# A hybrid decoder block on eight cores: x in 4 KB rows, its squares on two engines, parameter transfers moved between weight tiles

## Chip, cores and metric

One Trainium2 chip; the program runs on all 8 cores, each on its own share of the rows. The time is the device time in microseconds of the slowest core.

## The reference

One decoder layer: an RMS-normalised input feeds a differential attention and a diagonal state-space branch; both are gated, mixed and followed by a squared-ReLU MLP.

```python
h = rmsnorm(x, g_mix)
q, k, v, u, gate_a, gate_s = jnp.split(h @ w_in, SPLITS, axis=-1)
attn = diff_attention(q, k, v, rel_bias, lam, subln_g, lam_init)
y = s5_ssm(u, a_re, a_im, log_dt, b_re, b_im, c_re, c_im, d_skip)
z_val, z_gate = jnp.split(jax.nn.gelu(y) @ w_glu, 2, axis=-1)
mixed = jax.nn.sigmoid(gate_a) * attn + jax.nn.sigmoid(gate_s) * z_val * jax.nn.sigmoid(z_gate)
x = x + mixed @ w_out
x = x + jnp.square(jax.nn.relu(rmsnorm(x, g_mlp) @ w1)) @ w2
return rmsnorm(x, g_final)
```

x is 512 x 1024 in float32. lam is made from the four lambda vectors. Each core produces 64 of the 512 output rows.

## The kernel before, in words

All weights lie in memory as 124 units of 128 x 1024 float32 (512 KB each, one 4 KB row per partition), in the order in which TensorE uses them. SyncE's queue issues nearly every transfer, in an order written out by hand. Units 0 to 35 go into a ring of eight tiles (raw); unit u may be issued when unit u - 8 is used. Later units (u from 36) go into 42 other places as these come free, with at most eight in flight; some of them are taken from the ring order early (one late unit after each of units 8 to 16). The queue's waits are in load_unit: four of the late places are the tile xh, and they wait for four, and then for all eight, of the z products (L374 and L376).

The start: ScalarE's queue loads ssm_rates and the lambdas. SyncE's queue loads x as four token tiles of 128 rows (L332), each into two halves of a tile [P, 2, TOK, 512], so in 2 KB rows; then cols (the gains, L333), units 0 and 1, the eight parameter transfers of load_params (L341), and units 2, 3, ... (L348). ScalarE squares and sums each tile (L482) and takes a root (L486); VectorE takes the reciprocal (L763) and scales the tile in place (L765); TensorE transposes it (L1173) into eight PSUM banks. ScalarE and VectorE copy the banks out with the gain as hT (L505, L769). Meanwhile 40 transposes of the identity run on TensorE (L1164). VectorE works on the state-space parameters and the lambda products (L736, L739) before its first scaling.

Then TensorE's work: twelve units in the pattern one SSM input unit (L1191 and L1188, all 512 tokens) and two query units (L1213, own 64 tokens); rb and oneh give the bias row after unit 0 (L1232). Eight heads follow, each with a unit of keys (L1244, units 12, 15, ...), two gate units and the scores; VectorE's table work, bbd and cbd need b_nat and c_nat; mask is added to the biases on GpSimd (L449); gsub scales the gate in set_ga. Then the z products (z_tile, L1157 to L1159), values, the output projection (x_own is added at its seed, L1354) and the MLP, whose 64 units are used at L1213 and L1384.

Of the kernel before, what the change touches and what calls it, by code (L numbers as in the profile page):

```python
# [26 lines left out]
P = 128  # L27
# [55 lines left out]
WARM_START, WARM_OUT, WARM_H2 = 40, 6, 10  # L83
# [18 lines left out]
def build(nc, x, units, ssm_rates, ssm_bc, cols_of, sub_gain, lambdas, rel_bias, onehot, key_mask, g_final, out):  # L102
# [51 lines left out]
    xh = sb("xh", [P, 2, TOK, D_MODEL // 2])  # L154
# [22 lines left out]
    def late_places(name, places, offset):  # L177
        t = sb(f"late_{name}", [P, places, 1024], offset=offset)
        return [t[:, i, :] for i in range(places)]

    free_p, bbd_p, bbT_p, bb_p, decay_p, e1_p, lam_p, cbd_p, raw_p, qd_p, pk_p, xh_p, xhi_p, whi_p, zt_p = (
# [3 lines left out]
         ("pk", "Pm", 0, 1), ("xh", "xh", 0, 4), ("xhi", "lam_T", 8192, 2), ("whi", "u_sb", 0, 2), ("zt", "hT", 0, 4)))  # L185
    raw_p = raw_p[U_LATE % RING:] + raw_p[:U_LATE % RING]
    late = (free_p + bbd_p + bbT_p + bb_p + decay_p + raw_p[0:2] + e1_p + raw_p[2:3] + lam_p + cbd_p + raw_p[3:]
# [14 lines left out]
    c_nat = sb("c_nat", [P, 2, PAIRS, SSM_GROUP], offset=at["u_own"])  # L202
    em = sb("em", [P, 2, 1024], offset=at["lam_T"] + 8192)
# [9 lines left out]
    xh_lo = sb("xh_lo", [P, 2, TOK, D_MODEL // 2], F32R, offset=at["xh"])  # L213
# [27 lines left out]
    x_squared = sem("x_squared"); x_rt = sem("x_rt"); x_rstd = sem("x_rstd"); x_scaled = sem("x_scaled")  # L241
# [44 lines left out]
    def raw_of(u):  # L286
        return raw[:, u % RING, :] if u < U_LATE else late[LATE_ORDER[u - U_LATE]]
# [42 lines left out]
    def _(sp):  # L330
        for t in range(TOK):
            sp.dma_start(xh[:, :, t, :], x[P * t:P * t + P, :].rearrange("p (h c) -> p h c", h=2)).then_inc(x_in[t], 16)  # L332
        sp.dma_start(cols[:, :], cols_of).then_inc(cols_in, 16)  # L333

        def load_params():
            for src, dst, done in ((rel_bias, rb[:, :], rel_in), (onehot, oneh[:, :], rel_in),
                                   (x[SEQ - OWN:, 0:512], x_own[0:OWN, :], x_own_in), (x[SEQ - OWN:, 512:], x_own[OWN:P, :], x_own_in),
                                   (ssm_bc[:, 0:2], b_nat[:, :, :, :], bc_in), (ssm_bc[:, 2:4], c_nat[:, :, :, :], bc_in),
                                   (bass.AP(sub_gain.tensor, 0, [[0, P], [1, V_DIM]]), gsub[:, :], gsub_in),
                                   (bass.AP(key_mask.tensor, 0, [[0, P], [1, SEQ]]), mask[:, :], mask_in)):  # L340
                sp.dma_start(dst, src).then_inc(done, 16)  # L341

        def load_unit(u):
# [35 lines left out]
            sp.dma_start(late[place], units[u]).then_inc(late_in[n % LATE_FLIGHTS], 16)  # L379
# [11 lines left out]
        for u in range(U_LATE):  # L391
            load_unit(u)
            if u == 1:
                load_params()
# [28 lines left out]
    def _(pool):  # L423
# [33 lines left out]
        def split_xh(tiles):  # L457

            for t in tiles:
                pool.wait_ge(xh_hi_done, t + 1)  # L460
                TT(xh_lo[:, :, t, :], xh[:, :, t, :], xh_hi[:, t, :].bitcast(F32).rearrange("p (h c) -> p h c", h=2), ALU.subtract).then_inc(xh_lo_done, 1)  # L461
# [8 lines left out]
    def _(act):  # L470
        COPY = ACT.Identity

        for src, dst, done in ((ssm_rates, prm[:, 0:3, :], rates_in),
                               (bass.AP(lambdas.tensor, 0, [[0, P], [1, 4 * HEAD_DIM]]),
# [3 lines left out]
        def square_x(t):  # L478
            act.wait_ge(x_in[t], 16)
            if t:  # L480
                act.wait_ge(x_squared, t)
            nc.scalar.activation(junk[:, :].rearrange("p (h c) -> p h c", h=2), xh[:, :, t, :], ACT.Square, accum_out=ms[:, 0, t:t + 1]).then_inc(x_squared, 1)  # L482

        def root_x(t):
            act.wait_ge(x_squared, t + 1)
# [12 lines left out]
        for t in range(TOK):  # L498
            square_x(t)
            root_x(t)  # L500

# [1048 lines left out]
```

## Time and profile before

| | us |
|---|---|
| median of 3 runs | 276.51 |
| lowest, highest | 275.36, 279.3 |
| time of the profiled execution | 276.51 |
| span of its slowest core (core 7) | 274.6 |
| span of its fastest core (core 1) | 268.1 |

The span is measured from the first to the last instruction of a core. The difference between the profiled execution's time and the slowest span lies outside the instructions. Windows and times in the rows are counted from a core's own first instruction.

### The profile page before, as it was taken

The page shows a single profiled execution, that of the slowest core. Times are in us where ns is not written, and L with a number is a line of the kernel's source. Part 1 is how long each engine was busy: PE and PEld are TensorE (multiplying, and loading weights), DVE is VectorE, ACT ScalarE, POOL GpSimd, SP SyncE. Part 2 cuts the span into 40 slices and gives each one's busy share as a digit, 9 for nine tenths or more (in the row PEclk, how much of TensorE's full clock was granted, in tenths as well). Part 3 has the DMA queues.
Part 4 walks back from the last instruction along what each step waited for, and adds up shares of the span by engine and source line. Part 5 has one row for each costly group of instructions (what it writes and reads, how often), then busy time and mean ns, then how long its engine had stood idle before and what let it go on. Part 6 is the DMA issues. An engine that isn't in the chain of part 4 may idle for free.

```text
span 274.6 us, 4146 instructions; the slowest of 8 cores (268.1 to 274.6 us)
## 1 busy us (share of the span) xinstructions
PE 258.5 (94%) x1610; PEld 144.4 (53%) x1610; DVE 122.0 (44%) x306; ACT 64.9 (24%) x133; POOL 28.2 (10%) x35
## 2 busy tenths in 40 slices
PE   7687899999999999999999999999899999999972
PEld 7542244445668465455464568789456565433210
DVE  0667999980200898898946531111212122200001
ACT  4872000142721112342064331121221110000002
POOL 7000000001001101034607000000000000000000
PEclk9999599999999999999999999999999999999999
DMA  5998999859996347685779999924999999999991
GB/s 117 345 166 181 339 336 338 281 142 300 295 318 242 115 155 202 178 295 195 239 207 326 314 335 329 355 88 128 288 323 330 323 356 347 340 302 328 325 323 44
DMA packets 22347, 72.02 MB, mean 262 GB/s; under 512 B 3096, under 2 KB 3352, under 8 KB 22328
## 3 DMA queue, kind: packets, MB, share of 16 engines
q1 hardware_dynamic: 21696, 70.82, 80.9%
q10 hardware_dynamic: 632, 0.94, 1.5%
q8 instruction: 13, 0.21, 0.3%
q14 instruction: 6, 0.05, 0.1%
HBM read 70.83 MB, written 0.92 MB: 261 GB/s over the span
## 4 chain that ended last, share of the span: by engine, by line
PE 57%; DMA 34%; SPq 6%; issue 1%; ACT 1%; DVE 0%
PE ps L1244 20%; PE ps L1213 10%; DMA raw<-units 7%; PE ps L1188 6%; DMA late_bbd<-units 5%; DMA late_whi<-units 5%; DMA late_zt<-units 5%; DMA late_pk<-units 5%; DMA late_free<-units 5%; DMA late_lam<-units 4%; PE ps L1257 3%; PE ps L1157 3%; PE ps L1159 3%; PE ps L1158 3%; PE ps L1191 3%; PE ps L1269 3%
## 5 line engine op out<-in xcount | busy, mean ns | idle before, releaser
L1244 PE MATMUL ps<-hT,raw 128*128 128x512 f32 x128 | 56.3, 593 | 0.0
L1244 PEld LDWEIGHTS ps<-hT,raw 128*128 128x128 f32 x128 | 24.2, 190 | 30.5 <-issue 30.5
L1213 PE MATMUL ps<-raw,hT 128*64 128x256 f32 x192 | 24.7, 397 | 2.6 <-DMA raw<-units 2.6
L449 POOL TENSOR_TENSOR bias<-bias,mask 128x512 f32<-128x512 f32 x8 | 11.8, 1476 | 122.7 <-DMA bias<-frow_dram 122.7
L1188 PE MATMUL ps<-raw,hT 128*128 128x512 f32 x48 | 21.7, 601 | 0.0
L1213 PEld LDWEIGHTS ps<-raw,hT 128*64 128x64 f32 x192 | 12.8, 140 | 11.6 <-issue 3.2
L852 DVE CUSTOM_DVE_ANT_0 Pm<-ps,bias 128x512 f32<-128x512 f32 x8 | 5.5, 685 | 27.3 <-PE ps L1257 27.3
L511 ACT ACTIVATE tmp<-ps 128x256 f32<-128x256 f32 x12 | 4.5, 386 | 49.4 <-PE ps L1213 45.4
L1188 PEld LDWEIGHTS ps<-raw,hT 128*128 128x128 f32 x48 | 8.8, 190 | 13.6 <-issue 12.8
L1134 DVE SCALAR_TENSOR_TENSOR fr<-ps,x_rs 128x256 f32<-128x256 f32 x8 | 3.4, 425 | 23.8 <-PE ps L1222 23.8
L1145 DVE TENSOR_TENSOR result<-ps,gfin 128x512 f32<-128x512 f32 x1 | 0.7, 692 | 29.8 <-ACT x_sq L702 29.8
L540 ACT ACTIVATE kT<-ps 128x512 f32<-128x512 f32 x8 | 4.8, 598 | 36.5 <-PE ps L1244 36.5
L1157 PE MATMUL ps<-wT_hi,xh_hi 128*128 128x512 f32 x32 | 13.0, 406 | 0.0
L1159 PE MATMUL ps<-wT_hi,xh_lo 128*128 128x512 f32 x32 | 12.5, 390 | 0.0
L1158 PE MATMUL ps<-wT_lo,xh_hi 128*128 128x512 f32 x32 | 12.5, 389 | 0.0
L1097 DVE TENSOR_SCALAR ZT<-ps,cols 128x512 f32<-128x512 f32 x4 | 3.0, 750 | 20.2 <-PE ps L1159 20.2
L544 ACT ACTIVATE Pm<-Pm,mx 128x512 f32<-128x512 f32 x8 | 5.8, 720 | 25.4 <-DVE mx L856 25.4
L461 POOL TENSOR_TENSOR xh_lo<-xh,xh_hi 128x1024 fp32r<-128x1024 f32 x4 | 11.3, 2834 | 0.0
L1164 PE MATMUL ps<-ident 128*128 128x128 f32 x56 | 9.2, 337 | 1.8 <-POOL ident L436 1.8
L1269 PEld LDWEIGHTS ps<-combine,Pm 128*128 128x128 f32 x64 | 8.3, 191 | 3.7 <-issue 3.1
L1164 PEld LDWEIGHTS ps<-ident 128*128 128x128 f32 x56 | 8.6, 180 | 2.6 <-POOL ident L436 1.8
L1191 PE MATMUL ps<-raw,hT 128*64 128x512 f32 x32 | 9.4, 715 | 0.4 <-DMA raw<-units 0.3
(301 smaller groups left out, 405.6 us busy)
## 6 DMA issues: line engine op xcount, KB each, us to landing
raw<-units SPq DMA_DIRECT2D x36, 512.0 KB, 10.2
late_free<-units SPq DMA_DIRECT2D x26, 512.0 KB, 12.5
late_raw<-units SPq DMA_DIRECT2D x16, 512.0 KB, 11.5
late_lam<-units SPq DMA_DIRECT2D x8, 512.0 KB, 10.3
late_xh<-units SPq DMA_DIRECT2D x8, 512.0 KB, 9.5
xh<-x SPq DMA_DIRECT2D x4, 512.0 KB, 8.3
bias<-frow_dram SPq DMA_DIRECT2D x32, 64.0 KB, 3.1
late_e<-units SPq DMA_DIRECT2D x4, 512.0 KB, 9.3
```

Source lines behind the costliest of these rows:

```text
L449: nc.gpsimd.tensor_tensor(bias[:, h % 2, :], bias[:, h % 2, :], mask[:, :], ALU.add).then_inc(bias_masked, 1)
L461: TT(xh_lo[:, :, t, :], xh[:, :, t, :], xh_hi[:, t, :].bitcast(F32).rearrange("p (h c) -> p h c", h=2), ALU.subtract).then_inc(xh_lo_done, 1)
L1157: MM(dst, a_hi, b_hi, start=start, stop=False)
L1158: MM(dst, a_hi, b_lo, start=False, stop=False)
L1159: return MM(dst, a_lo, b_hi, start=False, stop=stop)
L1164: nc.tensor.transpose(ps[:, 1, 0:P], ident[:, :], ident[:, :])
L1188: mm = MM(ps[:, B_SSM + t, :], hT[:, k, WIN * t - OWN:WIN * t + OWN], w_in, start=(k == 0), stop=(k == KT - 1))
L1191: MM(ps[OWN * e:OWN * e + OWN, B_SSM, :], hT[:, k, first:first + OWN], w_in, start=(k == 0), stop=(k == KT - 1), tile_position=(0, OWN * e))
L1213: mm = MM(ps[OWN * e:OWN * e + OWN, group_bank(g), 0:256].rearrange("p (n v) -> p n v", v=P), rows[:, k, :], columns[:, :, e, :], start=(i ...
L1244: mm = MM(ps[:, B_K, :], raw_of(u)[:, c], hT[:, k, :], start=(k == 0), stop=(k == KT - 1))
L1257: MM(ps[:, B_ATT, :], q_diag[:, h, :], kT[:, :], start=True, stop=True).then_inc(score_ready, 1)
L1269: mm = MM(turned_w(h)[:, t, :], Pm[:, P * t:P * t + P], combine[:, :], start=True, stop=True)
```

## The change

x goes into one tile [P, TOK, 1024], so that a row is one piece of 4 KB. cols moves from SyncE's queue to ScalarE's, between the rates and the lambdas. load_params is taken apart: rb and oneh follow unit 1, b_nat and c_nat unit 3, mask and gsub unit 11, x_own unit 22. ScalarE squares tiles 0 and 2, VectorE tiles 1 and 3 with one fused multiply-and-sum each. The lambda products stand behind the scalings on VectorE, and the scaling of gsub moves into set_ga. The transposes of the identity ahead of x are 36, with two more ahead of each of tiles 1 to 3. The four late places in xh are each two half rows of two token tiles, so the units that go there are written in 2 KB rows; all other units keep 4 KB.

```diff
-WARM_START, WARM_OUT, WARM_H2 = 40, 6, 10
+WARM_START, WARM_X, WARM_OUT, WARM_H2 = 36, 2, 6, 10
-    xh = sb("xh", [P, 2, TOK, D_MODEL // 2])
+    xh = sb("xh", [P, TOK, D_MODEL])
+    xh_p = [xh[:, 2 * (j % 2):2 * (j % 2) + 2, 512 * (j // 2):512 * (j // 2) + 512] for j in range(4)]
+    junk2 = sb("junk2", [P, 1024], offset=at["wT"] + 4096)
         for t in range(TOK):
-            sp.dma_start(xh[:, :, t, :], x[P * t:P * t + P, :].rearrange("p (h c) -> p h c", h=2)).then_inc(x_in[t], 16)
-        sp.dma_start(cols[:, :], cols_of).then_inc(cols_in, 16)
+            sp.dma_start(xh[:, t, :], x[P * t:P * t + P, :]).then_inc(x_in[t], 16)
...
+            if place in range(L_XH, L_XHI):
+                src = src.rearrange("p (h c) -> p h c", h=2)
...
             if u == 1:
-                load_params()
+                load_rows()
+            if u == 3:
+                load_bc()
+            if u == 11:
+                load_masks()
+            if u == K_UNIT[3] + 1:
+                load_x_own()
...
         for src, dst, done in ((ssm_rates, prm[:, 0:3, :], rates_in),
+                               (cols_of, cols[:, :], cols_in),
...
         def root_x(t):
-            act.wait_ge(x_squared, t + 1)
+            if t % 2:
+                act.wait_ge(x_squared_dve, t // 2 + 1)
+            else:
+                act.wait_ge(x_squared, t // 2 + 1)
...
-        for t in range(TOK):
+        for t in (0, 2):
             square_x(t)
             root_x(t)
+            root_x(t + 1)
...
+        def square_x(t):
+            dve.wait_ge(x_in[t], 16)
+            if t > 1:
+                dve.wait_ge(x_squared_dve, 1)
+            nc.vector.tensor_tensor_reduce(out=junk2[:, :], in0=xh[:, t, :], in1=xh[:, t, :], scale=1.0, scalar=0.0,
+                                           op0=ALU.mult, op1=ALU.add, accum_out=ms[:, 0, t:t + 1]).then_inc(x_squared_dve, 1)
...
+        square_x(1)
+        scale_x(0)
+        scale_x(1)
+        square_x(3)
+        scale_x(2)
+        scale_x(3)
+        dve.wait_ge(lam_in, 16)
+        for j in range(2):
+            link(TT(lamv[:, j, 0, :], lamv[:, j, 0, :], lamv[:, j, 1, :], ALU.mult))
...
         for t in range(TOK):
+            if t:
+                keep_warm(WARM_X, t)
             pe.wait_ge(x_scaled, t + 1)
```

## Rows read from the trace of the kernel before

**Rows 1.** The page's slices of the span, in tenths busy: TensorE

```profile
PE   7687899999999999999999999999899999999972
```

**Rows 2.** The chain that ended last, core 7: start us, us, what

```profile
12.61 17.95 DMA raw<-units
...
187.02 0.33 SPq L379
```

**Rows 3.** The waits of SyncE's queue: us in total, times, longest

```profile
SPq L376 <- PE ps L1159: 10.0, 1, 10.0
```

**Rows 4.** Spans and granted clocks by core

```profile
core 5: 270.7 us, clock 0.989
...
core 7: 274.6 us, clock 0.985
```

**Rows 5.** Timeline of TensorE, core 7: start us, us, operation [idle before]

```profile
16.27 1.94 PE L1191 MATMUL ps<-raw,hT 128*64 128x512 f32 x8 [0.17 <-ACT hT L505]
...
28.36 1.97 PE L1213 MATMUL ps<-raw,hT 128*64 128x256 f32 x8 [2.62 <-DMA raw<-units]
30.60 3.68 PE L1191 MATMUL ps<-raw,hT 128*64 128x512 f32 x8 [0.26 <-DMA raw<-units]
```

**Rows 6.** Core 5: the first unit in the timeline, the chain after z

```profile
17.67 1.94 PE L1191 MATMUL ps<-raw,hT 128*64 128x512 f32 x8 [0.17 <-ACT hT L505]
...
182.96 0.33 SPq L379
```

**Rows 7.** Core 7: stretch, us, PE, PEld, DVE, ACT, POOL, PEclk, DMA share, GB/s

```profile
30.60:34.20 3.60, 3.60 (x8) 0.77 (x8) 3.46 (x33) 0.00 (x0) 0.00 (x0) 0.50 1.02 362
```

**Rows 8.** Timeline of SyncE's queue, core 7

```profile
11.41 0.67 SPq L341 DMA_DIRECT2D mask<-key_mask  x1
12.13 12.17 SPq L348 DMA_DIRECT2D raw<-units  x7
```

**Rows 9.** Stretches, one of core 7 and one of core 1

```profile
20.00:22.00 2.00, 2.00 (x6) 0.91 (x5) 0.82 (x8) 1.99 (x4) 0.00 (x0) 1.00 0.84 49
...
20.00:24.00 4.00, 4.00 (x11) 1.57 (x10) 2.13 (x18) 2.48 (x4) 0.00 (x0) 1.00 1.01 354
```

**Rows 10.** Stretches of the start: three of core 7, then core 6

```profile
0.00:4.00 4.00, 2.17 (x10) 2.18 (x11) 0.26 (x2) 2.07 (x5) 3.35 (x21) 1.00 0.34 89
4.00:8.00 4.00, 4.00 (x26) 4.00 (x25) 0.30 (x2) 1.27 (x3) 1.86 (x3) 1.00 0.80 203
8.00:12.00 4.00, 2.06 (x18) 1.58 (x17) 3.28 (x14) 3.93 (x8) 0.00 (x0) 1.00 1.00 349
...
6.00:8.00 2.00, 1.86 (x18) 1.62 (x15) 0.00 (x0) 0.00 (x0) 0.00 (x0) 1.00 0.54 119
```

**Rows 11.** Core 2's unit 12: its issue, issue to landing, its use

```profile
L348 SPq DMA_DIRECT2D raw<-units x1: 508/508/508, 35.1 to 35.1; - x1
...
DMA to landing us min/median/max: 16.0/16.0/16.0
...
53.90 7.13 PE L1244 MATMUL ps<-hT,raw 128*128 128x512 f32 x16
```

**Rows 12.** VectorE, core 7: lambda products (timeline), a 128x1024 multiply (groups by form)

```profile
7.70 0.36 DVE L736 TENSOR_TENSOR lamv<-lamv 128x64 f32<-128x64 f32 x2 [4.14 <-DMA lamv<-lambdas]
...
L889 DVE TENSOR_TENSOR em<-lam_t,pw 128x1024 f32<-128x1024 f32 x1 | 1.2, 1226 | 0.0
```

**Rows 13.** Timeline, core 7: tile 3's square and scaling, VectorE's hT

```profile
12.50 1.06 ACT L482 ACTIVATE junk<-xh 128x1024 f32<-128x1024 f32 x1
...
14.21 0.75 DVE L765 TENSOR_SCALAR xh<-xh,rstd 128x1024 f32<-128x1024 f32 x1
...
15.57 2.72 DVE L769 TENSOR_SCALAR hT<-ps,cols 128x512 f32<-128x512 f32 x4 [0.61 <-PE ps L1173]
```

**Rows 14.** Timeline of ScalarE, core 0: the last square

```profile
14.27 1.06 ACT L482 ACTIVATE junk<-xh 128x1024 f32<-128x1024 f32 x1 [0.21 <-DMA xh<-x]
```

**Rows 15.** A stretch of core 6

```profile
12.00:14.00 2.00, 2.00 (x10) 1.97 (x11) 0.96 (x3) 1.93 (x7) 0.00 (x0) 0.50 0.91 287
```

More of the change, by code:

```diff
@@ L178, in late_places @@
         t = sb(f"late_{name}", [P, places, 1024], offset=offset)
[L179 to L181 removed]
+        return [t[:, i, :].rearrange("p (h c) -> p h c", h=2) for i in range(places)]
+    free_p, bbd_p, bbT_p, bb_p, decay_p, e1_p, lam_p, cbd_p, raw_p, qd_p, pk_p, xhi_p, whi_p, zt_p = (
         late_places(name, places, at[first] + skip) for name, first, skip, places in
@@ L286, in raw_of @@
     def raw_of(u):
-        return raw[:, u % RING, :] if u < U_LATE else late[LATE_ORDER[u - U_LATE]]
+        return raw[:, u % RING, :].rearrange("p (h c) -> p h c", h=2) if u < U_LATE else late[LATE_ORDER[u - U_LATE]]
     def hT_ready(eng, k):
@@ L331, in _, with load_rows, load_bc, load_masks @@
         for t in range(TOK):
-            sp.dma_start(xh[:, :, t, :], x[P * t:P * t + P, :].rearrange("p (h c) -> p h c", h=2)).then_inc(x_in[t], 16)
-        sp.dma_start(cols[:, :], cols_of).then_inc(cols_in, 16)
[L335 to L341, printed above, removed]
+            sp.dma_start(xh[:, t, :], x[P * t:P * t + P, :]).then_inc(x_in[t], 16)
+        def load_rows():
+            for src, dst in ((rel_bias, rb[:, :]), (onehot, oneh[:, :])):
+                sp.dma_start(dst, src).then_inc(rel_in, 16)
+        def load_bc():
+            sp.dma_start(b_nat[:, :, :, :], ssm_bc[:, 0:2]).then_inc(bc_in, 16)
+            sp.dma_start(c_nat[:, :, :, :], ssm_bc[:, 2:4]).then_inc(bc_in, 16)
+        def load_masks():
+            sp.dma_start(mask[:, :], bass.AP(key_mask.tensor, 0, [[0, P], [1, SEQ]])).then_inc(mask_in, 16)
+            sp.dma_start(gsub[:, :], bass.AP(sub_gain.tensor, 0, [[0, P], [1, V_DIM]])).then_inc(gsub_in, 16)
+        def load_x_own():
+            for e in range(2):
+                sp.dma_start(x_own[OWN * e:OWN * e + OWN, :], x[SEQ - OWN:, 512 * e:512 * e + 512]).then_inc(x_own_in, 16)
         def load_unit(u):
@@ L378, in load_unit @@
                 sp.wait_ge(unit_used, U_OUT)
-            sp.dma_start(late[place], units[u]).then_inc(late_in[n % LATE_FLIGHTS], 16)
+            dst, src = late[place], units[u]
+            if place in range(L_XH, L_XHI):
+                src = src.rearrange("p (h c) -> p h c", h=2)
+            else:
+                dst = dst.rearrange("p h c -> p (h c)")
+            sp.dma_start(dst, src).then_inc(late_in[n % LATE_FLIGHTS], 16)
         def load_bias(h):
@@ L758, in _, with scale_x @@
         STT(out=row(ABS), in0=row(RED), scalar=-1.0, in1=row(RED), op0=ALU.mult, op1=ALU.max).then_inc(args_ready, 1)
-        for t in range(TOK):
+        def square_x(t):
[4 more added lines that the diff above has]
+                                           op0=ALU.mult, op1=ALU.add, accum_out=ms[:, 0, t:t + 1]).then_inc(x_squared_dve, 1)
+        def scale_x(t):
             dve.wait_ge(x_rt, t + 1)
@@ L1038, in set_ga @@
         def set_ga():
+            dve.wait_ge(gsub_in, 16)
+            TS(gsub[:, :], gsub[:, :], (1.0 - LAM_INIT) * 0.5, None, ALU.mult).then_inc(gsub_ready, 1)
             dve.wait_ge(gsub_ready, 1)
```

51 lines of the change are left out of this document (25 added, 26 removed).

## The prediction

> **What bounds the kernel now.** The page's slices first: TensorE is busy nearly throughout [rows 1], so a share of busy time says little. The chain that ended last says which engine counts when. On core 7 it runs through the transfer queue and a transfer of 17.95 us until 30.6, through TensorE until 187.0, and then through transfers into the late buffers until 268, with a short tail [rows 2]. The hand-over at 187.0 matters most: the queue's own waits show it standing 10.0 us for the last z product [rows 3], so the last, transfer-bound part cannot begin before TensorE has come through. Nothing cushions a delay in the first 30 us: every microsecond there reaches the end.
>
> Then the cores. Core 7 has 274.6 us and the next slowest 270.7, and the kernel's time is the slowest core's [rows 4]. Core 7 starts its first weight unit before core 5 does (16.27 against 17.67 us), yet leaves the z products later (187.02 against 182.96) [rows 2, 5, 6]. It takes 170.8 us where core 5 takes 165.3: 5.5 us more. TensorE's timeline holds the reason [rows 5]: it stood 2.62 us for unit 2 and 0.26 us for unit 3, and unit 3's first eight matmuls, behind that pause, took 3.68 us instead of 1.94. In that stretch the granted clock is 0.50, the 1.2 GHz level [rows 7]. That is 2.9 us of waiting and 1.7 us in this one group; its neighbours share the rest.
>
> Why unit 2 is late stands in the queue's timeline [rows 8]: x, cols, units 0 and 1, then eight parameter transfers with mask as the last, and only at 12.13 us unit 2. On core 7 gsub and mask move badly: 49 GB/s between 20 and 22 us with the DMA engines 84% busy, where core 1 moves 354 GB/s from 20 to 24 [rows 9].
>
> **The change, part by part.**
>
> *Parameters between weight tiles.* Units 0 to 3 now have only rb and oneh (81 KB) among them; about 1 MB of parameters leaves the way of unit 2. Its transfer needs x, three units and little else, 3.9 MB. Core 7 had moved 4 x 89 + 4 x 203 = 1170 KB by 8 us and then 349 GB/s [rows 10]: 8 + 2.73/0.349 = 15.8 us. The slowest engine trails the mean: x and its companions (2.25 MB) pass at 11.1 by the same rates, and the last tile's square starts at 12.50 [rows 13], so 1.4 us more, 17.2. Unit 2 is wanted at 28.36 - 2.62 = 25.7 [rows 5]: the stall goes, and with it 5.5 us on core 7. What is late next is the other cores: only 274.6 - 270.7 = 3.9 us counts [rows 4].
>
> *gsub and mask* follow unit 11 and lie ahead of unit 12, which starts the keys of head 0. The bytes ahead of unit 12 are those of before less x_own (0.25 MB, 0.75 us). Core 2's unit 12 is issued at 35.1, lands 16.0 us later at 51.1 and is used at 53.9, a cushion of 2.8 us, with the parameters already paid for [rows 11]. That cushion hides them; without it the core would lose what is missing, one for one. Behind them on the queue stand a late unit and units 12 and 13. The mask is read after head 0's bias has come, gsub's scaling moves into set_ga after head 5, b_nat and c_nat follow unit 3 and x_own unit 22, all ahead of their use. Their issues cost the queue 0.67 us each at most [rows 8], in a stretch in which it waits for TensorE: nothing.
>
> *cols* goes to ScalarE's queue, a second queue beside the first: one small issue less on SyncE, no byte less for the engines, 0. It stands ahead of the lambdas, for which VectorE waited 4.14 us until 7.70 [rows 12], before the first tile landed; so taking that wait away yields nothing on core 7. The lambda operations now stand between the last scaling and hT, 0.36 us for the products [rows 12] and as much again for the sums; 0.61 us of VectorE was idle there [rows 13]. 0.2 us is exposed.
>
> *Squares on two engines.* Before, ScalarE paces: a square each 1.5 us, and from the start of the last one to the end of its scaling 14.21 + 0.75 - 12.50 = 2.46 us [rows 13]. Core 7 is chained from a first landing near 8.0; core 0's last square waits for its tile until 14.27 [rows 14]. After, VectorE runs, in this order: square 1, scale 0, scale 1, square 3, scale 2, scale 3. A scale is 0.75 and a reciprocal with its gaps 0.2, so 0.95 [rows 13]. The fused multiply-and-sum has no row at this size. Its lower end is the one-operand form, 0.75; its upper end the two-operand multiply of 128x1024, 1.226 [rows 12], with 0.4 for reading out the sum and the waits. I take 1.3, nearest to the two-operand row. The last scaling ends at the later of (x1 landed + 2 x 1.3 + 4 x 0.95 = 6.4) and (x3 landed + 1.3 + 1.9 = 3.2). With landings as they are, this is no gain: x1 on core 7 passes 1.2 MB at 8.1, lands near 9.5 [rows 10], and 9.5 + 6.4 = 15.9 against 14.96; on core 0 it is 14.27 + 3.2 = 17.5 against 14.27 + 2.46 = 16.7. So +0.85, from +0 (squares of 0.75) to +1.6 (1.6). The split pays only if tiles land sooner.
>
> *4 KB rows.* Until 8 us core 7's engines moved 89 and 203 GB/s at 34 and 80% busy, and core 6's 119 GB/s at 54% from 6 to 8; from 8 us the same 2 KB rows run at 349 and 100% [rows 10]. So the row size does not limit a full queue. The poor start may be eight cores starting at once (gain 0) or too few bytes per row in flight (up to a doubling until 8 us: 1.17 MB more, 3.3 us sooner). I take 1.3 us, nearer to nothing, since the 349 row has the same form. The Trainium skill (DMA: Bandwidth & Descriptors, Why small descriptors are slow) puts a fixed 3 cycles on each packet beside one per 32 B; by that a 2 KB row loses 2% to a 4 KB one, and the tiles would land 0.1 us sooner. The row of the full queue agrees; the rows before it show another limit.
>
> The start in sum: squares +0.85, landings -1.3, lambdas +0.2, so -0.25. On the slow cores, which decide, more of the first 8 us is idle, so I take -0.5. Bounds: -2 and +1.8.
>
> *Warm transposes.* 36 instead of 40, then 2 between tiles, which end before the tile they wait for. The pause before tile 0 grows to about 3 us. On core 6 a pause of that kind was followed by a clock of 0.50 from 12 to 14 us [rows 15], with its first unit no slower for it. Priced at 0; upper bound +1.7, the first unit's group at the lower clock as in rows 5.
>
> *The late units in the x place*, eight of them, are now written in 2 KB rows. By rows 10 the rate is equal: 0; upper bound 5% of 8 x 1.6 us, 0.6.
>
> Total, on the profiled time. The span is 274.6, its time 276.51, which is also the median; 1.9 us lies outside. 274.6 - 3.9 (stall, up to the next core) - 0.5 (start) = 270.2, plus 1.9 is **272.1 us**, 1.6% less.
>
> **Rivals.**
>
> A, *the poor start was a matter of row size*. The tiles land about 3 us sooner; VectorE's 6.4 us chain then limits, and the start gains 2 us: 274.6 - 3.9 - 2.0 + 1.9 = 270.6. For it: engines half idle on core 6 while the queue was full. Against: 349 GB/s in the same form.
>
> B, *the start gets longer*. Landings unchanged, VectorE's chain +0.85, lambdas +0.2, 0.3 of cold clock: the stall still goes. 274.6 - 3.9 + 1.3 + 1.9 = 273.9.
>
> C, *the stall moves to unit 12* (slower than before). Ahead of unit 2 gsub and mask lost core 7 some 4 us against core 1 (2 us at 49 against 354 GB/s is 1.7 of them) [rows 9]. If they do so just ahead of unit 12, on a core with core 2's cushion of 2.8, TensorE waits there and falls to the lower clock: up to 5.5 us again, on 270.7 and B's longer start of 1.3: 277.5 + 1.9 = 279.4. It decides from the point at which unit 12 lands later than about 53 us; a landing up to 1.5 us beyond costs only itself.
>
> D, *it doesn't do what it says*: core 7 was slow in its memory, not by the order; units 2 or 3 are late again, 276.
>
> **How the numbers follow.** Forecast 0.43, A 0.23, B 0.17, C 0.12, D 0.05. The range reaches from A's side, 269.8, over B and D to 277.0, and leaves out most of C and the low tail. 2% is about what a measurement of this kernel tells from no change; it is 5.5 us, below 271.0 or above 282.0. Below 271.0 lie three quarters of A and a quarter of the forecast: 0.28. Above 282.0: the worst of C, 0.03. Between: 0.69.
>
> **What the profile after would show.** No TensorE wait for raw between 20 and 30 us and clock 1.00 there on every core; unit 2 issued near 6 us; x squares from 7 us, two on each engine, VectorE's near 1.3 us; the first unit's matmuls near 15.8 to 17.2 on all cores; spans within 3 us of each other; the z products still ending the queue's wait. Wrong would be: a wait for raw at 50 to 54 us; VectorE squares of 2 us or more; x tiles landing as late as before (B); a first unit before 15 us (A); transfers after z slower than now.

## The result: slower, 0.7%

The changed kernel takes 277.28 us in the median of 20 executions, the kernel before 275.24 in 20 beside it: a ratio of 1.0069, interval [1.0040, 1.0099]. It is a small loss where 1.6% of gain was forecast. One execution took 317.74 us. Such executions, of 298 us and more, are left out of every comparison and average below; there are few, except for 21 of 83 beside e9 to e12, and why they come stays open. The ratios, and the column "slowest within 1.5%" of the table further down, also leave out executions of a slower state, those more than 1.5% above the fastest of their kernel; these are 31 among the executions of e1 to e17, all of the kernel before.

The profiled execution took 278.11 us, with a span of 276.2. All spans of the kernel after, by core:

```profile
core 0: 271.6 us, clock 0.986
core 1: 276.2 us, clock 0.987
core 2: 273.9 us, clock 0.991
core 3: 272.6 us, clock 0.991
core 4: 275.5 us, clock 0.988
core 5: 271.1 us, clock 0.998
core 6: 272.6 us, clock 0.985
core 7: 273.2 us, clock 0.990
```

They answer to [rows 4]. Before, one core had 274.6 and the other seven at most 270.7; the mean of all eight was 270.3 and is 273.3 now. The outlier is gone, and the rest has become longer: the spans now lie 5.1 us apart, where the forecast had named 3.

**Slices and chain.** TensorE's slices after, against [rows 1]:

```profile
PE   7569999999998999999999999998999999999672
```

The pause in slices 4 and 5 (7, 8 before) has gone; slices 2 and 3 (6, 8 before) hold more idle time. The chain that ended last, core 1 (start us, us, what; some lines of it), against [rows 2]:

```profile
2.12 11.62 DMA xh<-x
...
13.77 1.23 DVE junk L785
...
15.92 1.72 PE ps L1215 x8
...
18.07 1.71 PE ps L1215 x8
19.77 1.87 PE ps L1233 x8
```

Before, the chain's first long piece was a weight transfer until 30.6. Now it is an x tile, then VectorE's square, then transposes of 1.7 us for eight: the set-up of hT is on the path.

**The stall is gone.** TensorE's timeline, core 1, against [rows 5] (L1233 and L1230 are the first unit, the 16 of L1255 are units 1 and 2, the second L1233 is unit 3):

```profile
19.70 1.94 PE L1233 MATMUL ps<-raw,hT 128*64 128x512 f32 x8
21.57 5.42 PE L1230 MATMUL ps<-raw,hT 128*128 128x512 f32 x12
...
28.09 1.95 PE L1255 MATMUL ps<-raw,hT 128*64 128x256 f32 x16
29.86 1.89 PE L1233 MATMUL ps<-raw,hT 128*64 128x512 f32 x8
```

No bracket names raw, on any core between 20 and 34 us. SyncE's queue on the same core, against [rows 8]; the last line is units 2 and 3, issued from 5.86 on, where unit 2 had gone out at 12.13:

```profile
4.14 1.68 SPq L338 DMA_DIRECT2D oneh<-onehot  x1
5.86 2.80 SPq L357 DMA_DIRECT2D raw<-units  x2
```

And the stretch of core 7 in which gsub and mask had crawled at 49 GB/s [rows 9], now 358 GB/s (columns as in rows 7):

```profile
20.00:22.00 2.00, 2.00 (x9) 0.71 (x6) 1.60 (x6) 1.97 (x4) 0.00 (x0) 1.00 0.97 358
```

The last z product still releases the queue, as in [rows 3]; core 1's waits:

```profile
SPq L385 <- PE ps L1199: 9.6, 1, 9.6
```

**The start is longer.** The first unit begins at 18.82 us in the mean of the eight cores (17.16 to 20.60), before at 17.02 (16.27 to 18.05). Core 1, VectorE's timeline, against [rows 12, 13] (L785 the square of tiles 1 and 3, L792 scalings, L802 and L805 the lambdas):

```profile
7.83 1.23 DVE L785 CUSTOM_DVE_ANT_0 junk<-xh 128x1024 f32<-128x1024 f32 x1 [0.69 <-DMA xh<-x]
...
13.77 1.23 DVE L785 CUSTOM_DVE_ANT_0 junk<-xh 128x1024 f32<-128x1024 f32 x1 [2.98 <-DMA xh<-x]
...
15.11 0.75 DVE L792 TENSOR_SCALAR xh<-xh,rstd 128x1024 f32<-128x1024 f32 x1
...
15.97 0.75 DVE L792 TENSOR_SCALAR xh<-xh,rstd 128x1024 f32<-128x1024 f32 x1
16.64 0.35 DVE L802 TENSOR_TENSOR lamv<-lamv 128x64 f32<-128x64 f32 x2
17.03 0.34 DVE L805 TENSOR_REDUCE nlam<-lamv 128x1 f32<-128x64 f32 x2
18.60 2.73 DVE L809 TENSOR_SCALAR hT<-ps,cols 128x512 f32<-128x512 f32 x4 [1.23 <-PE ps L1215]
```

Tile 1 is there at 7.8, tile 3 only at 13.77, after VectorE has stood 2.98 us for it. A stretch of the same core between the two tells what the engines did:

```profile
8.00:10.00 2.00, 0.01 (x1) 0.02 (x1) 1.97 (x5) 0.36 (x2) 0.00 (x0) 1.00 0.97 65
```

The DMA engines are 97% busy and move 65 GB/s. Core 1 is the worst here: the eight cores move 192 GB/s in the mean, the other seven 122 to 347. Then TensorE, the tile transposes (L1215) and the warm ones (L1204):

```profile
9.99 1.09 PE L1215 MATMUL ps<-ident,xh 128*128 128x128 f32 x8 [2.00 <-DVE xh L792]
10.91 0.38 PE L1204 MATMUL ps<-ident 128*128 128x128 f32 x2
11.13 1.04 PE L1215 MATMUL ps<-ident,xh 128*128 128x128 f32 x8
12.01 0.38 PE L1204 MATMUL ps<-ident 128*128 128x128 f32 x2
15.92 1.72 PE L1215 MATMUL ps<-ident,xh 128*128 128x128 f32 x8 [3.53 <-DVE xh L792]
17.43 0.63 PE L1204 MATMUL ps<-ident 128*128 128x128 f32 x2
17.86 1.91 PE L1215 MATMUL ps<-ident,xh 128*128 128x128 f32 x8
```

After 3.53 us of idling the same eight transposes take 1.72 and 1.91 us instead of 1.04; the granted clock is 0.56 from 16 to 18 us and 0.59 from 18 to 20, mostly the 1.2 GHz level. Two scalings end within 0.86 us of each other, so tile 3's transposes also stand behind those of tile 2.

Averaged over the cores of the two profiles: tile 3 lands 0.4 us later (13.06 to 13.46), the last square starts 0.4 later (13.15 to 13.56), the last scaling 0.9 later (14.85 to 15.76), the first unit 1.8 later. And the part from the queue's release by z to the end grew from 87.66 to 88.97 us. So 1.8 and 1.3 us are the 3 us; the part between is 165.6 in both, as core 7's stall of 5.5 us stands in the mean of before (0.7 us for each core of eight).

### The profile page after: what moved, and what is told of

Same layout as the page of the kernel before. It is cut to its first block, busy times and chain, and to the rows that moved or that the text cites. A ratio compares the mean times of both kernels' runs of the same rounds, so it can differ in the third digit from the quotient of the medians.

```text
span 276.2 us, 4153 instructions; the slowest of 8 cores (271.1 to 276.2 us)
## 1 busy us (share of the span) xinstructions
PE 257.6 (93%) x1612; PEld 145.0 (52%) x1612; DVE 126.1 (46%) x310; ACT 62.6 (23%) x129; POOL 28.5 (10%) x35
## 2 busy tenths in 40 slices
DMA packets 22859, 72.02 MB, mean 261 GB/s; under 512 B 3096, under 2 KB 3352, under 8 KB 22840
## 4 chain that ended last, share of the span: by engine, by line
PE 62%; DMA 33%; SPq 2%; DVE 1%; issue 1%; ACT 1%
PE ps L1286 20%; PE ps L1255 11%; PE ps L1230 8%; DMA late_bbd<-units 5%; DMA late_free<-units 5%; DMA late_zt<-units 5%; DMA late_pk<-units 5%; DMA late_whi<-units 5%; DMA late_lam<-units 4%; DMA xh<-x 4%; PE ps L1299 3%; PE ps L1197 3%; PE ps L1199 3%; PE ps L1198 3%; PE ps L1311 3%; PE ps L1233 3%
## 5 line engine op out<-in xcount | busy, mean ns | idle before, releaser
L1255 PE MATMUL ps<-raw,hT 128*64 128x256 f32 x192 | 23.6, 386 | 0.0
L1230 PE MATMUL ps<-raw,hT 128*128 128x512 f32 x48 | 21.7, 601 | 0.0
L1255 PEld LDWEIGHTS ps<-raw,hT 128*64 128x64 f32 x192 | 12.6, 136 | 8.4 <-issue 2.8
L1230 PEld LDWEIGHTS ps<-raw,hT 128*128 128x128 f32 x48 | 8.8, 190 | 12.8 <-issue 12.0
L1204 PE MATMUL ps<-ident 128*128 128x128 f32 x58 | 9.7, 328 | 1.8 <-POOL ident L456 1.8
L1215 PE MATMUL ps<-ident,xh 128*128 128x128 f32 x32 | 5.8, 338 | 5.5 <-DVE xh L792 5.5
L1204 PEld LDWEIGHTS ps<-ident 128*128 128x128 f32 x58 | 8.6, 174 | 2.6 <-POOL ident L456 1.8
```

The costliest lines, as they stand in the source:

```text
L1204: nc.tensor.transpose(ps[:, 1, P * t:P * t + P], ident[:, :], ident[:, :])
L1230: mm = MM(ps[:, B_SSM + t, :], hT[:, k, WIN * t - OWN:WIN * t + OWN], w_in, start=(k == 0), stop=(k == KT - 1))
L1255: mm = MM(ps[OWN * e:OWN * e + OWN, group_bank(g), 0:256].rearrange("p (n v) -> p n v", v=P), rows[:, k, :], columns[:, :, e, :], start=(i ...
```

## The experiments

The experiments ran in five groups, each beside the kernel before on one chip: e1 to e4, e5 to e8, e9 to e12, e13 to e15, e16 and e17. The kernel before differs by 1% from group to group, so only distances to it are compared across groups. Which core is slowest is mostly luck, so the table sets a steadier measure beside the ratio: the mean span of the eight cores, averaged over the timed executions, less the same of the kernel before in that group (standard error 0.1 to 0.25 us). "Slowest" is the same for the slowest core's span (standard error 0.3 to 0.5 us); taken over the executions within 1.5%, the mean core stands 0.04 to 0.24 us higher on every line. First unit and tail (from z's release to the end) are means over the cores of one profiled execution (e7's tail without core 4, whose timeline of the queue does not show where z released it).

| run | ratio, interval | mean core | slowest | slowest within 1.5% | first unit | tail |
|---|---|---|---|---|---|---|
| e1 spread alone | 1.0006 [0.9981, 1.0032] | +0.24 | -0.33 | +0.17 | 17.07 | 87.06 |
| e2 change, lambdas ahead of cols | 1.0058 [1.0027, 1.0089] | +1.81 | +1.20 | +1.70 | 18.03 | 88.35 |
| e3 change, squares on ScalarE | 1.0039 [1.0006, 1.0073] | +1.43 | +0.66 | +1.17 | 17.89 | 88.48 |
| e4 change, x layout of before | 1.0061 [1.0027, 1.0094] | +1.71 | +1.15 | +1.66 | 19.09 | 87.44 |
| e5 the change | 1.0029 [0.9995, 1.0064] | +2.21 | +0.87 | +1.41 | 18.41 | 89.00 |
| e6 change, more warm transposes | 1.0026 [0.9988, 1.0063] | +1.57 | +0.46 | +1.00 | 18.47 | 89.23 |
| e7 before, split squares alone | 1.0027 [0.9987, 1.0067] | +0.76 | +0.50 | +1.04 | 18.50 | 88.06 |
| e8 change (see text) | 1.0030 [0.9998, 1.0063] | +2.15 | +0.85 | +1.40 | 18.83 | 89.12 |
| e9 e4 with late rows of 2 KB | 1.0088 [1.0049, 1.0127] | +2.40 | +1.70 | +2.15 | 19.27 | 88.20 |
| e10 before, cols and lambda order | 0.9999 [0.9954, 1.0044] | +0.10 | +0.19 | +0.64 | 17.76 | 87.00 |
| e11 e1, broadcast on SyncE's queue | 0.9969 [0.9934, 1.0003] | -0.79 | -1.62 | -1.18 | 16.03 | 87.68 |
| e12 change, units wait for x | 1.0022 [0.9977, 1.0067] | +1.81 | +0.71 | +1.15 | 18.54 | 87.67 |
| e13 change, broadcast on SyncE's queue | 0.9984 [0.9942, 1.0026] | +0.40 | -0.88 | +0.22 | 17.29 | 89.59 |
| e14 e13, squares on ScalarE | 0.9978 [0.9946, 1.0010] | -0.36 | -1.60 | -0.50 | 17.16 | 88.76 |
| e15 e11 again | 0.9932 [0.9889, 0.9974] | -1.18 | -2.15 | -1.06 | 16.88 | 88.49 |
| e16 e11, 50 warm transposes | 0.9966 [0.9932, 1.0000] | -1.45 | -1.90 | -0.82 | 16.99 | 88.75 |
| e17 the change | 1.0041 [1.0001, 1.0082] | +2.01 | +0.81 | +1.88 | 19.04 | 89.25 |

### What was the stall worth?

**e1_spread_only**: the kernel before, with the parameters issued, and gsub scaled, as in the change and nothing else.

```
-            if u == 1:
-                load_params()
+            if u == 1:
+                load_rows()
+            if u == 3:
+                load_bc()
+            if u == 11:
+                load_masks()
+            if u == K_UNIT[3] + 1:
+                load_x_own()
...
```

> The kernel before with the parameter transfers spread between the weight tiles and nothing else (cols stays behind x on SyncE's queue, 2 KB rows, squares on ScalarE). If the spread is the good part of the change and the start the bad one: first unit at 16.3 to 18.1 us as before, no wait for raw at units 2 and 3 on any core, time about 1.5 to 3 us under before (ratio 0.990 to 0.995). If the spread itself costs (a poorer prefetch, mask and gsub ahead of unit 12): ratio 1.00 or more with the start unchanged.

No core waits for raw at units 2 and 3, and the time is the same: 274.29 us against 274.47; the expected 1.5 to 3 us did not come. What goes is the upper end: the highest execution is 275.28, before's 277.97. The kernel before's slowest core lies on average 3.2 to 4.1 us over its mean core, those of e7 and e10, which keep its order of the parameters, 3.6 and 3.8, those with the new order 2.4 to 3.1 (e16 3.5). The stall is real in single executions, but the slowest core is at -0.33 us over all executions and +0.17 over those within 1.5%, neither clear of its standard error of 0.3, and not 3.9 us less.

**e7_split_squares_only**: the kernel before with the split squares alone.

```
-        for t in range(TOK):
+        for t in (0, 2):
             square_x(t)
             root_x(t)
+            root_x(t + 1)
...
+        square_x(1)
+        scale_x(0)
...
```

> The kernel before with the squares shared by ScalarE and VectorE and nothing else. Theory: the chain behind the last tile is 3.2 us instead of 2.46 and tile 0 waits for tile 1's square, so that the pause of TensorE grows and its clock falls: first unit 0.9 to 1.7 us later, ratio 1.003 to 1.006. Rival: ScalarE was the pace, and the split wins 0.3 to 0.7 us: ratio 0.998.

The mean core loses 0.76 us, and in the profile the first unit is 1.5 us later than before's, as expected. Stalls of 0.3 to 1.8 us at units 2 and 3 show on four cores of it. e1, which has the new order of the parameters and no split, shows none, so the order is what removes them.

### Why is the start late?

**e2_lambdas_first**: the change with the lambda broadcast ahead of cols on ScalarE's queue.

```
-                               (cols_of, cols[:, :], cols_in),
                                (bass.AP(lambdas.tensor, 0, [[0, P], [1, 4 * HEAD_DIM]]),
-                                lamv..., lam_in)):
+                                lamv..., lam_in),
+                               (cols_of, cols[:, :], cols_in)):
```

> The changed kernel with the lambdas ahead of cols on ScalarE's queue, the order of the kernel before. Theory 1, the broadcast of the lambdas was pushed by cols into the time of x tiles 2 and 3 and takes their engines (65 GB/s at 8 to 10 us on core 1): tiles 2 and 3 land 1 to 2 us sooner, first unit at 17.3 us in the mean of the cores instead of 18.6, time 1 to 1.5 us less (ratio to before about 1.002). Theory 2, the tiles are late because units 0 to 3 are issued right behind them and other cores' weight traffic takes the memory: landings and ratio unchanged, 1.007.

**e3_squares_on_act**: the change with all four squares on ScalarE again.

```
-        for t in (0, 2):
+        for t in range(TOK):
             square_x(t)
             root_x(t)
-            root_x(t + 1)
...
```

> The changed kernel with all four squares on ScalarE again. If VectorE's longer chain (3.2 us behind the last landing against 2.46) delays the first unit: 0.75 us less from the last tile's landing to the first unit, time 0.7 us less (ratio 1.004). If the chain is hidden by late tiles and the clock: no change, 1.007.

**e4_old_x_layout**: the change with x as two halves in 2 KB rows and the late units in its place in 4 KB rows, as before.

```
-    xh = sb("xh", [P, TOK, D_MODEL])
+    xh = sb("xh", [P, 2, TOK, D_MODEL // 2])
...
```

> The changed kernel with x in the old layout: x in 2 KB rows, the eight late units of the x place in 4 KB rows. Theory A, 2 KB rows of the late units slow the last part: from the z products to the end 87.7 us in the mean of the cores instead of 89.0. Theory B, 4 KB rows of x brought tile 0 sooner but not tile 3: tile 0 about 1 us later, tile 3 unchanged. Together ratio 1.002 if both hold, 1.007 if the layout has no part in it.

These three, in one group, give a mean core 0.4 to 0.8 us under the change's +2.2 (from other groups) and a time still above before's. No one of them is the whole cause. The best case of e2 and of e4 was a ratio of 1.002; both missed it. In e4 tile 0 lands 1.6 us later than in the change, tile 3 0.2 us later, and the tail is 87.44, as its two theories have it; but the first unit is no sooner (19.09). e3 agrees with e7: the split costs 0.8 us.

**e5_change_again** and **e6_more_warm** (54 transposes of the identity at the start and 8 between tiles, instead of 36 and 2):

```
-WARM_START, WARM_X, WARM_OUT, WARM_H2 = 36, 2, 6, 10
+WARM_START, WARM_X, WARM_OUT, WARM_H2 = 54, 8, 6, 10
```

> The changed kernel itself once more, so that its terms are compared with the other experiments on the mean span of the eight cores: ratio 1.007; mean span of a core about 3 us above that of before if the start (1.8 us later in the profile) and the last part (1.3 us longer) both carry over to all runs; 1.5 us above if the profile was a bad draw.

> The changed kernel with 54 transposes ahead of x instead of 36 and 8 between tiles instead of 2. If the clock that falls to the 1.2 GHz level in the longer pause ahead of tile 0 is what stretches the last tiles' transposes: the time from the last scaling's start to the first unit falls from 2.4 to 3.5 us to 2.1 on all cores, first unit 0.7 us sooner, ratio 0.0025 lower than the changed kernel. If the clock costs nothing at the start: unchanged.

e5 comes out between its two cases: the 3 us of the first profile are 2.2 us of the mean core over all executions. e6's mean core gains 0.64 us on it. From 16 to 20 us, when the change does its last transposes and the first unit, a stretch of 2 us at a clock of 0.75 or less shows on four cores in its first profile, on six in e5's and six in e17's, and on none in e6 or the kernel before (where five cores have one between 12 and 16 us). It is not the whole story: e10 has four such cores too, and a mean core of +0.10. Core 1 of e6, TensorE:

```profile
15.00 1.09 PE L1215 MATMUL ps<-ident,xh 128*128 128x128 f32 x8 [0.93 <-DVE xh L792]
15.93 1.04 PE L1204 MATMUL ps<-ident 128*128 128x128 f32 x8
16.80 1.04 PE L1215 MATMUL ps<-ident,xh 128*128 128x128 f32 x8
```

The transposes keep 1.04 us. The price stands in the same lines: tile 3 was scaled at 15.80 and its transposes begin at 16.80, behind the eight warm ones. So the first unit is no sooner; the gain lies behind it, 165.0 us from there to z, where four profiles of the change (e5, e17, e8, the first) have 165.4 to 166.3.

e5 also shows rival C in one place. Core 3, at unit 12:

```profile
58.62 1.55 PE L1286 MATMUL ps<-hT,raw 128*128 128x512 f32 x3 [1.45 <-DMA raw<-units]
```

**e8_x_rows_2k** writes the x transfers of the change as two 2 KB pieces per row.

```
-            sp.dma_start(xh[:, t, :], x[P * t:P * t + P, :])
+            sp.dma_start(xh[:, t, :].rearrange("p (h c) -> p h c", h=2), x[...].rearrange("p (h c) -> p h c", h=2))
```

> The changed kernel with its own layout (the late units of the x place in 2 KB rows) but x loaded in 2 KB pieces. If the late units' 2 KB rows lengthen the last part: from the z products to the end 88.5 to 89 us as in the changed kernel, against 87.4 in the old layout. If 4 KB rows of x help the start: first unit 0.3 to 0.8 us later than in the changed kernel, ratio 0.001 to 0.003 higher; if not, the same.

It has 22859 packets like the change, where 2 KB rows would have given 512 more: the pieces lie side by side and were moved as one. It tests nothing of row size; it is the change once more, and agrees with e5 (+2.15 and +2.21).

**e12_units_wait_for_x**: SyncE issues unit 0 only when x tile 1 has landed.

```
+        sp.wait_ge(x_in[1], 16)
```

> The change with one wait added: SyncE issues weight unit 0 only when x tile 1 has landed. Theory crowding: units issued early by all eight cores take rate from x tiles 2 and 3; with the wait those tiles land 0.5 to 1 us sooner and the first unit begins sooner than in e5 (18.4), near 17.6, with the mean core 0.8 us better than the change. Rival: the tiles are limited by the broadcast's slow packets and by the common rate of the start; then tiles 2 and 3 land as before, the units later, and the mean core is equal or up to 1 us slower than the change (+2.2 over before).

Unit 0 goes out at 7.3 to 9.1 us, where the change has it at 2.6 to 3.2. The first unit begins at 18.54, and from 8 to 10 us the cores move 199 GB/s in the mean, the change's 192. Weight units issued before tile 1 has landed are not what holds up tiles 2 and 3; at most 0.4 us of the mean core hangs on them. Units issued after that run beside tiles 2 and 3 here as well; what they cost e12 doesn't show.

### The broadcast

The lambdas are 1 KB read once for each of 128 partitions. The issue of that transfer on core 1, from issue to landing, before:

```profile
lamv<-lambdas ACTq DMA_DIRECT2D x1, 128.0 KB, 6.7
```

and after:

```profile
lamv<-lambdas ACTq DMA_DIRECT2D x1, 128.0 KB, 10.7
```

Means over the cores: 6.8 us before, 10.5 after; 7.8 in e2 (x in 4 KB rows, ahead of cols), 8.5 in e4 (2 KB rows, behind cols). Place and row size each push it later, from the time before tile 0 is there into the time of tiles 2 and 3.

The single packets of the trace show what it does there. From 8 to 10 us, over the eight cores of the change, the broadcast's 1 KB rows hold the DMA engines for 29% of the time and the 4 KB rows of SyncE's queue take 256 ns each; in e13, where the broadcast has moved away, these take 217 ns each and hold the engines for 99%. On core 1 of the change, 34 rows of the broadcast take 625 ns each, almost three times as long as a 4 KB row in e13. In the kernel before, the broadcast holds 14% from 2 to 6 us.

The GB/s of five stretches, mean of eight cores, and what is moved from 2 to 10 us:

| kernel | 2-4 | 4-6 | 6-8 | 8-10 | 10-12 | MB, 2-10 |
|---|---|---|---|---|---|---|
| before | 113 | 153 | 248 | 332 | 311 | 1.69 |
| the change | 261 | 200 | 239 | 192 | 288 | 1.79 |
| e4 | 102 | 239 | 213 | 241 | 333 | 1.59 |
| e11 | 125 | 232 | 294 | 326 | 300 | 1.95 |
| e13 | 232 | 220 | 253 | 299 | 294 | 2.01 |

The Trainium skill (DMA: Bandwidth & Descriptors, Queues, rings and completion order) says that each engine takes turns between queues, a packet at a time. If a row is a packet, as the trace has them here, a broadcast on ScalarE's queue would by that get its turns about half as often beside 4 KB rows of x as beside 2 KB rows, an estimate. The later landing with 4 KB rows (10.5 against 8.5 us) agrees in direction only.

**e10_cols_and_lambdas**: the kernel before with cols on ScalarE's queue ahead of the lambdas and the lambda operations behind the scalings.

```
-        sp.dma_start(cols[:, :], cols_of).then_inc(cols_in, 16)
...
         for src, dst, done in ((ssm_rates, prm[:, 0:3, :], rates_in),
+                               (cols_of, cols[:, :], cols_in),
...
```

> The kernel before with two edits only: cols on ScalarE's queue ahead of the lambdas, and the lambda operations of VectorE behind the scalings. Theory that the order of the lambda broadcast matters (e2): the broadcast then moves later, beside the x tiles, and its slow packets delay them; the first unit begins about 0.5 us later than before in the mean core and the mean core is 0.3 to 0.6 us slower. Rival: the cost of e2's order was chance; first unit and mean core within 0.2 us of before.

The first unit is 0.7 us later in its one profile, but the mean core is only +0.10: my expectation missed. Behind cols, but beside 2 KB rows, the broadcast lands after 8.1 us and does little harm, and neither do the lambda operations behind the scalings.

**e11_lambdas_on_sync**: e1, with the broadcast on SyncE's queue behind unit 1, cols on ScalarE's queue, and the lambda operations behind VectorE's share of hT.

```
             for src, dst in ((rel_bias, rb[:, :]), (onehot, oneh[:, :])):
                 sp.dma_start(dst, src).then_inc(rel_in, 16)
+            sp.dma_start(lamv..., bass.AP(lambdas.tensor, 0, [[0, P], [1, 4 * HEAD_DIM]])).then_inc(lam_in, 16)
...
```

> The kernel before with the parameters spread between the weight units, the lambda broadcast moved off ScalarE's queue to SyncE's behind the two first parameter transfers, cols on ScalarE's queue, and the lambda operations behind the scalings; x layout and squares as before. Theory that the broadcast's slow packets delay the x tiles: the last tiles land about 0.8 us sooner than in the kernel before, the first unit begins 0.5 to 0.8 us sooner (16.3 instead of 17.0) and the slowest core gains 1 us with the stall gone as well: ratio 0.996. Rival: the start is limited by the eight cores' traffic as such; first unit as before, ratio 1.000 to 1.001 as e1.

First unit at 16.03, mean core 1.0 us below e1's distance, slowest core -1.62 (-1.18 within 1.5%): close to the theory's numbers. The first unit of the same kernel in e15 is 16.88, so a single profile settles it to no better than 0.8 us.

**e13_change_lambdas_on_sync**: the same move within the change.

> The change with one thing moved: the lambda broadcast leaves ScalarE's queue and goes on SyncE's behind rb and oneh (behind unit 1), and the lambda products stand behind VectorE's share of hT. Theory that the broadcast beside the x tiles makes the start late: the first unit begins 1 us or more sooner than in the change (18.4 to 18.8), near 17.5, and the mean core falls from about +2.2 over the kernel before to +1.2 or less. Rival: the start is late because of the squares and the crowd of 4 KB rows, and the broadcast only mattered in the old order; then first unit within 0.3 of 18.5 and mean core +2.0 or more.

This settles most of the start. The mean core falls from +2.2 to +0.40 and the first unit comes at 17.29. Core 1, where the change moved 65 GB/s:

```profile
8.00:10.00 2.00, 0.21 (x2) 0.00 (x0) 1.56 (x4) 0.76 (x5) 0.00 (x0) 1.00 1.05 316
```

VectorE's timeline of that core: 0.31 us of waiting where it had been 2.98, though the square has the same 1.23:

```profile
11.67 1.23 DVE L786 CUSTOM_DVE_ANT_0 junk<-xh 128x1024 f32<-128x1024 f32 x1 [0.31 <-DMA xh<-x]
```

TensorE's pause is 0.87 us, and the transposes stay at the fast level:

```profile
13.82 1.09 PE L1216 MATMUL ps<-ident,xh 128*128 128x128 f32 x8 [0.87 <-DVE xh L793]
14.75 0.38 PE L1205 MATMUL ps<-ident 128*128 128x128 f32 x2
14.97 1.04 PE L1216 MATMUL ps<-ident,xh 128*128 128x128 f32 x8
```

The edit also takes 0.7 us of lambda operations out from ahead of VectorE's hT. In the change they were covered: on core 1 they had ended at 17.37 and hT began at 18.60, behind the transposes, and on every core VectorE stood 0.18 to 1.48 us for these. Rival C shows in small here: cores 1 and 3 wait 0.36 and 0.51 us at unit 12.

**e14_and_squares_on_act** (e13 and e3 together) and **e15_e11_again**:

> As e13, and all four squares on ScalarE: against e11 only the 4 KB rows of x, the late units in 2 KB rows and the transposes between tiles (36 + 2 each instead of 40) are left of the change. Theory that what is left costs in the part after z: first unit near 16.7, tail about 0.8 us longer than e11's 87.7, mean core about 0.8 us over e11. Rival: with broadcast and squares taken out nothing of the change costs, and 4 KB rows bring x sooner; then the mean core is at or below e11's (-0.8 against the kernel before).

> The kernel of e11 once more, beside e13 and e14 on the same chip: parameters spread, lambda broadcast on SyncE's queue behind rb and oneh, cols on ScalarE's queue, x layout and squares as before. If e11's gain was real: ratio 0.997, mean core 0.8 us and slowest core 1.6 us below the kernel before, first unit near 16. If it was a draw: ratio 1.000 to 1.001 as e1.

e14 is 0.76 us under e13: the split squares for the third time (0.76, 0.78 from e3 against e5, 0.76). e15's mean core is 0.8 us under e14's, which is the price of what is left of the change: x in 4 KB rows, the late units in 2 KB rows, the transposes between tiles. The two profiles don't say where it lies: their tails are 0.3 us apart (88.76 and 88.49), not the 0.8 expected.

### The late rows

**e9_late_rows_2k**: e4 with the eight late units in x's place in 2 KB rows.

```
-    xh_p = late_places("xh", 4, at["xh"])
+    xh_halves = sb("late_xh", [P, 8, 512], offset=at["xh"])
+    xh_p = [xh_halves[:, 4 * (j // 2) + j % 2:4 * (j // 2) + j % 2 + 3:2, :] for j in range(4)]
```

> The change with x loaded as before (2 KB rows), and with the eight late weight units that land in x's place still written in two 2 KB pieces per partition, as the change does; against e4 only the shape of those eight writes differs. Theory late rows: they cost transfer time in the last, transfer-bound part. The part from the z products to the end then takes about 88.5 us in the mean core (e4 had 87.4), and the mean core is 1.1 us slower than e4's distance to the kernel before (+1.7), so +2.8. Rival: the row shape costs nothing late; then tail and distance are e4's, 87.4 and +1.7 within 0.4, and the longer tails of the change come from something else.

Tail 88.20 against e4's 87.44, mean core +2.40 against +1.71, in different groups; both differences are under the 1.1 us expected. The 10 us behind the queue's release, on a core of e4 whose release is at 183.02:

```profile
183.00:193.00 10.00, 9.22 (x139) 7.67 (x141) 2.25 (x7) 2.44 (x11) 0.00 (x0) 1.00 0.89 313
```

and on one of e9 with its release at 183.05:

```profile
183.00:193.00 10.00, 9.22 (x138) 7.70 (x140) 2.23 (x7) 2.45 (x11) 0.00 (x0) 1.00 0.86 281
```

Single cores scatter. The means of eight do not overlap: the eleven profiles with 2 KB late rows lie at 242 to 259 GB/s in these 10 us (mean 251), the eight with 4 KB rows (before, e1, e4, e7, e10, e11, e15, e16) at 270 to 285 (277). 26 GB/s over 10 us is 0.26 MB, 0.8 us at the 325 GB/s that follow. Tails say 88.8 against 87.8 in the mean of the same profiles, and 0.5 to 1.2 us within each group. Single tails do not always follow: e12's, with 2 KB late rows, is 87.67, as long as e11's with 4 KB.

### A last check

**e16_e11_50_warm** (`WARM_START` 50 instead of 40 in e11) and **e17_change_third**, on one chip:

> The kernel of e11 with 50 transposes of the identity at the start instead of 40 (they last about 1.5 us longer). In e11 and e15 seven of sixteen cores had a granted clock near 0.50 somewhere between 12 and 20 us; each such core loses up to 1 us. Theory that the pause before the x transposes is what lowers the clock: hardly any core falls, the part from the first unit to z is near 164.9 on undisturbed cores and the mean core gains 0.2 to 0.4 us over e11 (which was 0.8 to 1.2 below the kernel before). Rival: the pauses between the tiles lower it, or the longer row of transposes delays the x transposes; then it is equal to e11 or 0.3 us slower.

> The change itself beside e16 on the same chip, for a direct comparison with the version built on e11. If the accounts so far hold: mean core 2.2 us over the kernel before and slowest core 0.9 over (ratio 1.003 to 1.005), 3 us and 2.5 us over e16. If the first difference was a draw of the chip, ratio 1.000 or less.

e16 is as good as e11 and e15 (mean core -1.45, theirs -0.79 and -1.18), but three of its cores still fall to the lower clock between 16 and 20 us, after pauses of 2.5 to 3.6 us between the transposes of tiles 1 and 2: the longer first row of transposes doesn't keep them from it. Against the change on the same chip e16 takes 275.63 to 278.22 us, 0.9% less. e11's kernel, with or without the longer row, stands at 0.9969, 0.9932 and 0.9966 against the kernel before; the first interval just includes 1 and the third ends there. The change itself, measured four times, lies at 1.0069, 1.0029, 1.0030 (e8) and 1.0041: its loss is 0.3 to 0.7%.

## Why the prediction was wrong

**The stall: right mechanism, wrong size.** "The stall goes, and with it 5.5 us on core 7", of which 3.9 counted. It did go, at units 2 and 3 on every core. But the term of 3.9 us measured one profiled execution in which one core stood out. The kernel's time is the slowest core's in every execution, and e1 shows what removing the stall gives there: -0.33 us over all executions, +0.17 over those within 1.5%, no change in the time. This is the term that failed by most, by 3.6 us or more. Its lower end was wrong too: it let the slowest core come down to the next slowest of that one execution, 270.7, which lies 1.1 us over the mean of before without the stall (269.6). A kernel without the stall has its slowest core 2.4 to 3.5 us over its mean.

**The start: -0.5 forecast, +1.8 measured.** Rival B had the sign of the start (+1.3), though with the stall's 3.9 us it too came to a gain, 273.9. Its signs are the ones that came: x tiles landing as late as before, and a first unit at 17.16 to 20.60 where 15.8 to 17.2 was named. The terms:

- *Landings*, forecast -1.3. The last square starts 0.4 us later. With the 4 KB rows the rate is higher where rival A put it, 261 for 113 GB/s between 2 and 4 us; that is 0.3 MB. The broadcast takes it back: 332 to 192 GB/s between 8 and 10 us, again 0.3 MB. The step that failed is the one on cols and the lambdas, priced as "no byte less for the engines, 0" and "taking that wait away yields nothing": I asked who waits for the lambdas, not whom the broadcast keeps waiting. e13 puts that at 1.8 us of the mean core against e5, 1.6 against e17.
- *Squares*, forecast +0.85 at unchanged landings: 0.76 to 0.78 by e7, e3 and e14. VectorE's square took 1.23 us with 0.08 for the read-out, against 1.3 taken. Right.
- *Lambda operations*, forecast +0.2: nothing in the change's profile, where VectorE waits for transposes behind them on all eight cores.
- *Warm transposes*, priced at 0 with a bound of 1.7: 0.64 us of the mean core is what more of them give back (e6, 54 and 8); what 36 and 2 cost against the 40 of before no run shows. On a core that falls, 0.7 to 0.9 for each eight transposes. I took the 0.50 of [rows 15] as harmless since core 6's first unit was no slower. It fell there at tile 0, with three tiles still to come; in the change the long pause is before tiles 2 and 3, and the low clock reaches what is on the path.

**The late rows, priced at 0 with a bound of 0.6:** 0.7 to 0.8 us (e9 against e4, and the rates of the 19 profiles). The rate of [rows 10] held for a queue filled with x at the start; it did not carry over to the 10 us after z, where the rate falls by 9%. By the rule that the prediction cites from the Trainium skill (DMA: Bandwidth & Descriptors, Why small descriptors are slow) it would be 2%, an estimate; the measurement decides.

**gsub and mask hidden before unit 12:** mostly right. In the profile after no core waits there. In e5 one waits 1.45 us and in e13 two wait 0.36 and 0.51, so core 2's cushion of 2.8 us [rows 11] is not every core's.

**The sum.** Slowest core in the forecast 270.2, measured 276.2. Of the 6.0 us the start gives 2.3 in the mean of the cores (1.8, and the 0.5 not gained), the tail 1.3, and the part between 0.7 (165.6 against 164.9 on the seven cores of before that had no stall). The last 1.7 belongs to the stall's term again: core 1 lies 2.9 over its mean, where the forecast had reckoned with 1.1. That is no bad luck, for over all executions the change's slowest core lies 2.5 to 2.8 over its mean. The range ended at 277.0; the median is 277.28.

**What stays open:** the terms of the mean core (0.24 for the spread, 0.77 squares, 0.7 late rows, 0.64 clock, and the broadcast's 1.8) add to more than +2.2. They overlap, perhaps because a late tile lengthens the pause behind which the clock is low, and they were not taken apart further. Why rows of the broadcast hold an engine so long, and why 2 KB rows lose rate behind z and not in a full queue at the start, was not tried.

## What to carry to other kernels

Price a moved transfer by what it does to its neighbours on the DMA engines, not only by who waits for it: look at the GB/s of each stretch beside the engines' busy share, and put a slow-moving broadcast where nobody waits for the rest. A gain read from the slowest core of one execution is a gain over the luck of that execution; compare the mean of the cores before counting it. A late wait on TensorE's path can cost twice, once as a wait and once as the clock behind it.

## What the hardware showed

- While a 128 KB broadcast of 1 KB was under way, the worst core moved 65 GB/s with its DMA engines 97% busy; with it moved away, 316 GB/s. In the mean of eight cores it was 192 and 299. It is 128 KB beside 2 MB of x and taking it away gave the change's mean core 1.6 to 1.8 us.
- With x in 4 KB rows the cores moved 221 to 265 GB/s between 2 and 4 us (means of eight cores, ten profiles), with 2 KB rows 102 to 125 (nine profiles). From 10 to 12 us, with the broadcast out of the way in both, 4 KB rows have no lead: 294 in e13, 300 in e11.
- Two 2 KB pieces that lie side by side at both ends were moved as one 4 KB packet (e8: 22859 packets, as the change).
